# Weighting the expert results as they leave PSUM and adding them by accumulating gathers in the tail of a decoder layer

## The diff under test

Every expert's result rows are multiplied by their gate as they leave PSUM. For that the gates are computed at the start of the expert stage, stored to device memory (`gate_rows`), and for each expert the 96 rows of gates are gathered by token number (`gather_gates`). All sixteen experts' weighted rows are stored to `y_rows`, whose row 0 is zero. The matrix `hot`, its transposition and the TensorE spreading of the last expert are gone. The tail is eight indirect gathers with `compute_op=ALU.add` straight into `x_sb`: four with each token's lower row number, which wait for the first fifteen experts, and four with the higher one, which wait for the sixteenth's store. The final norm of all four tiles runs on ScalarE (mean, squares, rsqrt) and VectorE (scaling), none on GpSimd.

```diff
-MAIN = (E - 1) * CAP
+YROWS = 1 + E * CAP
...
-    c[:, C_ROW:C_ROW + E] = CAP * np.arange(E) - 1
+    c[:, C_ROW:C_ROW + E] = CAP * np.arange(E)
...
-    y_rows = nc.dram_tensor("y_rows", [MAIN, D], F32, kind="Internal").ap()
+    y_rows = nc.dram_tensor("y_rows", [YROWS, D], F32, kind="Internal").ap()
+    gate_rows = nc.dram_tensor("gate_rows", [S, E], F32, kind="Internal").ap()
...
+        out_pieces = [(0, whole), (1, whole), (2, left), (2, right), (3, left), (3, right)]
...
+            sp.wait_ge(zero_ready, 1)
+            sp.dma_start(y_rows[0:1, :], zero_row).then_inc(zero_out, 16)
...
+            sp.wait_ge(gates_ready, 1)
+            sp.dma_start(gate_rows_v, gate_all.rearrange("p (t e) -> p t e", e=E)).then_inc(gates_out, 16)
             sp.dma_start(ln_gb[:, 0, :], ln2_g.broadcast_to([P, D])).then_inc(ln2_in, 16)
...
-                    sp.wait_ge(y_ready, e + 1)
-                    sp.dma_start(y_rows[bass.ds(e * CAP, CAP), :], y_sb[0:CAP, :]).then_inc(y_out, 16)
+                sp.wait_ge(y_ready, e + 1)
+                if ahead == 0:
+                    sp.wait_ge(y_half, 1)
+                sp.dma_start(y_rows[bass.ds(e * CAP + 1, CAP), :], y_sb[0:CAP, :]).then_inc(y_out, 16)
 
             experts(sp, expert)
...
-            sp.wait_ge(y_out, 16 * E)
-            sp.wait_ge(first_added, 3)
-            sp.wait_ge(acc_ready, NT - 1)
+            for t in range(NT):
+                sp.wait_ge(y_in[t], 32)
             sp.sem_inc(m_step["added"], 1)
...
-            sp.wait_ge(fin_pool, 1)
-            sp.dma_start(out_v[0], x_sb[:, 0, :]).then_inc(out_done[0], 16)
-            for n, (t, half) in enumerate(((3, 0), (3, 1), (2, 0), (2, 1))):
-                cols = slice(half * 512, (half + 1) * 512)
+            for n, (t, cols) in enumerate(out_pieces):
                 sp.wait_ge(fin_ready, n + 1)
                 sp.dma_start(out_v[t][:, cols], x_sb[:, t, cols]).then_inc(out_done[t], 16)
             for t in range(NT):
-                sp.wait_ge(out_done[t], 32 if t >= 2 else 16)
+                sp.wait_ge(out_done[t], 16 * sum(u == t for u, _ in out_pieces))
...
-                if ahead == 0:
-                    pe.wait_ge(hot_ready, 1)
-                    turn_hot(hot, xg_bank[0]).then_inc(hot_turned, 1)
-                    stay_awake(1, xg_bank[1])
...
             peak_rows = load_peak(pe)
-            pe.wait_ge(hot_act, 1)
-            stay_awake(12, xg_bank[0])
-
-            more_chunks(pe, peak_rows, more, lambda: pe.wait_ge(m_step["added"], ROUNDS + 1),
-                        lambda: pe.wait_ge(last_low, 2))
-            for half in range(2):
-                pe.wait_ge(last_low, half + 1)
-                mm = spread_half(last_yH, last_yL, hotT[0:CAP, 0:P], add_banks[0], half)
-            mm.then_inc(last_full, 1)
-            for t in range(1, NT):
-                spread_rows(last_yH, last_yL, hotT[0:CAP, t * P:(t + 1) * P], add_banks[t]).then_inc(last_full, 1)
+            more_chunks(pe, peak_rows, more)
 
...
 
-            def number_rows(e, b):
+            def number_rows(e, b, gathered=None):
                 dve.wait_ge(idx_full, e + 1)
+                if gathered is not None:
+                    dve.wait_ge(gates_in[b], gathered)
                 nc.vector.tensor_scalar(idx[b][0:CAP, :], idx_bank[0:CAP, 0:1], S / 2, None, ALU.add)\
                     .then_inc(idx_ready, 1)
...
+                then(nc.vector.tensor_tensor(gate_all, sg, chosen, ALU.mult))
+                then(nc.vector.tensor_reduce(gsum, by_tile(gate_all), AX.X, ALU.add))
+                then(nc.vector.reciprocal(gsum, gsum))
+                nc.vector.tensor_tensor(by_tile(gate_all), by_tile(gate_all),
+                                        gsum.unsqueeze(2).broadcast_to([P, NT, E]), ALU.mult).then_inc(gates_ready, 1)
+
             split_gates(0, 0)
+            weigh_choices()
             split_rows(0, 0)
             mark_slots(2, onehot[0]).then_inc(onehot_ready, 1)
             mark_slots(3, onehot[1]).then_inc(onehot_ready, 1)
...
             def place_choices():
 
                 then(nc.vector.tensor_scalar(inpair, posm, CAP + 0.5, None, ALU.is_lt))
-                then(nc.vector.tensor_tensor(by_tile(inpair), by_tile(inpair),
-                                             cst[:, C_ROW + E:C_ROW + 2 * E].unsqueeze(1).broadcast_to([P, NT, E]),
-                                             ALU.mult))
+                then(nc.vector.tensor_tensor(inpair, inpair, chosen, ALU.mult))
                 then(nc.vector.tensor_tensor(by_tile(rank), by_tile(posm),
                                              cst[:, C_ROW:C_ROW + E].unsqueeze(1).broadcast_to([P, NT, E]), ALU.add))
-                then(nc.vector.tensor_tensor(first, first, inpair, ALU.mult))
-                then(nc.vector.tensor_tensor(inpair, inpair, chosen, ALU.mult))
-
-            def find_results():
-                for k in range(2):
-                    if k == 1:
-                        then(nc.vector.tensor_tensor(first, inpair, first, ALU.subtract))
-                    then(nc.vector.tensor_tensor(tmp64, gate_all, first, ALU.mult))
-                    then(nc.vector.tensor_reduce(gates[:, NT * k:NT * k + NT], by_tile(tmp64), AX.X, ALU.add))
-                    then(nc.vector.tensor_tensor(tmp64, rank, first, ALU.mult))
-                    then(nc.vector.tensor_reduce(yrow_f[:, NT * k:NT * k + NT], by_tile(tmp64), AX.X, ALU.add))
+                then(nc.vector.tensor_tensor(rank, rank, inpair, ALU.mult))
+                then(nc.vector.tensor_reduce(yrow_f[:, NT:2 * NT], by_tile(rank), AX.X, ALU.max))
+                then(nc.vector.tensor_reduce(yrow_f[:, 0:NT], by_tile(rank), AX.X, ALU.add))
+                then(nc.vector.tensor_tensor(yrow_f[:, 0:NT], yrow_f[:, 0:NT], yrow_f[:, NT:2 * NT], ALU.subtract))
                 nc.vector.tensor_copy(yrow, yrow_f).then_inc(yrow_ready, 1)
 
             gates_silu = act_g[0:CAP, :]
 
-            number_rows(2, 0)
-            number_rows(3, 1)
+            number_rows(2, 0, 16)
+            number_rows(3, 1, 16)
 
             def expert(e, i, b, ahead):
                 if ahead == 3:
                     dve.wait_ge(idx_full, e + 2)
                     mark_slots(e + 3, onehot[1 - b]).then_inc(onehot_ready, 1)
-                if ahead == 2:
...
                     split_rows(e + 1, 1 - b)
                 if ahead == 2:
                     place_choices()
-                if ahead == 1:
-                    mark_slots(e + 1, hot).then_inc(hot_ready, 1)
-                    find_results()
                 if ahead >= 1:
                     split_gates(e + 1, 1 - b)
...
 
-                    number_rows(e + 3, 1 - b)
...
 
-            dve.wait_ge(ax_ready, NT)
-            def add_choice(t, k):
-                ins = nc.vector.scalar_tensor_tensor(out=x_sb[:, t, :], in0=(ya[t], yb[t])[k],
-                                                     scalar=gates[:, NT * k + t:NT * k + t + 1],
-                                                     in1=x_sb[:, t, :], op0=ALU.mult, op1=ALU.add)
-                if k == 0:
-                    done(ins)
-                else:
-                    ins.then_inc(acc_ready, 1)
-                    dve.wait_ge(acc_ready, t + 1)
+            dve.wait_ge(y_full, E)
+            dve.wait_ge(gates_in[1], 16 * (E // 2))
+            dve.wait_ge(y_out, 16 * E)
+            nc.vector.tensor_scalar(y_sb[0:CAP, 512:D], y_bank[1][0:CAP, :], gate_row[1][0:CAP, E - 1:E], None,
+                                    ALU.mult).then_inc(y_half, 1)
 
             peak_rows = load_peak(dve)
...
-                                        last_yH[0:CAP, cols].bitcast(F32), ALU.subtract).then_inc(last_low, 1)
...
+
+            def scale_g(t):
+
+                dve.wait_ge(mean_ready, NT + t + 1)
+                nc.vector.scalar_tensor_tensor(out=wbuf[:, t * D:(t + 1) * D], in0=x_sb[:, t, :],
+                                               scalar=nmean[:, t:t + 1], in1=ln_gb[:, 0, :], op0=ALU.add,
+                                               op1=ALU.mult).then_inc(scaled_g, 1)
+
+            def scale_rstd(t, cols):
+                first = t * D + cols.start
+                nc.vector.scalar_tensor_tensor(out=x_sb[:, t, cols], in0=wbuf[:, first:first + cols.stop - cols.start],
+                                               scalar=rstd[:, t:t + 1], in1=ln_gb[:, 1, cols], op0=ALU.mult,
+                                               op1=ALU.add).then_inc(fin_ready, 1)
+
+            dve.wait_ge(ln2_in, 32)
...
-                                               in1=ln_gb[:, 0, :], op0=ALU.add, op1=ALU.mult).then_inc(scaled_g, 1)
-
-            def scale_rstd(t, cols):
-                nc.vector.scalar_tensor_tensor(out=x_sb[:, t, cols], in0=x_sb[:, t, cols], scalar=rstd[:, t:t + 1],
-                                               in1=ln_gb[:, 1, cols], op0=ALU.mult, op1=ALU.add).then_inc(fin_ready, 1)
-
-            dve.wait_ge(ln2_in, 32)
-
```

(206 more changed lines are left out.)

30 lines of the change are left out of this document (2 added, 28 removed).

## The computation

```python
def route(x2, w_router, router_bias):
...
    _, idx = lax.top_k(jnp.where(in_group, sel, -jnp.inf), TOP_K)
    gate = jnp.take_along_axis(s, idx, axis=-1)
    gate = gate / jnp.sum(gate, axis=-1, keepdims=True)
    return jnp.sum(jax.nn.one_hot(idx, N_EXPERTS, dtype=jnp.float32) * gate[..., None], axis=1)

def moe_ffn(x, comb, w_gate, w_up, w_down):
...
    for e in range(N_EXPERTS):
        h = jax.nn.silu(x2 @ w_gate[e]) * (x2 @ w_up[e])
        out = out + comb[:, e:e + 1] * (h @ w_down[e]).astype(jnp.float32)
    return out.astype(x.dtype).reshape(B, S, D)

def reference(...):
...
        x = layer_norm(ALPHA * x + mix, ln1_g[l], ln1_b[l])
        comb = route(x.reshape(-1, D), w_router, router_bias)
        x = layer_norm(ALPHA * x + moe_ffn(x, comb, w_gate[l], w_up[l], w_down[l]), ln2_g[l], ln2_b[l])
```

## The kernel as it stood

| | us |
|---|---|
| median of 3 runs | 585.1 |
| lowest, highest | 581.81, 586.68 |
| the profiled execution: its time | 585.09 |
| the profiled execution: its span | 583.0 |

### One profiled run, no edit

The page is one execution under the profiler, slowest core; times in us unless marked ns, Lnnn a source line. Parts: engine busy times, 40 slices in busy tenths (PEclk is TensorE's granted clock), DMA queues, the critical chain, the costliest instruction groups (busy, mean ns, idle before and its releaser), DMA issues.

```text
span 583.0 us, 7382 instructions
## 1 busy us (share of the span) xinstructions
PE 533.0 (91%) x2672; PEld 390.9 (67%) x2672; DVE 413.8 (71%) x630; ACT 336.6 (58%) x499; POOL 95.5 (16%) x59
## 2 busy tenths in 40 slices
PE   5899999999999999588999999999999999998920
PEld 4467776877587888576777677777777776665710
DVE  3433544446653576765888988889888899988787
ACT  3333443435325235735877887877978778876371
POOL 0000000570000000013022220122210222000674
PEclk9999999999999999578999999999999999999975
DMA  8722220380007933379999999999999999970713
GB/s 274 219 72 74 72 74 7 109 319 1 1 1 279 411 142 108 147 259 353 350 378 382 386 397 359 378 388 401 398 373 387 386 401 410 376 302 15 245 70 144
DMA packets 39411, 143.51 MB, mean 246 GB/s; under 512 B 8244, under 2 KB 18612, under 8 KB 35288
## 3 DMA queue, kind: packets, MB, share of 16 engines
q1 hardware_dynamic: 36296, 132.14, 60.5%
q0 software_dynamic: 2944, 10.49, 5.7%
q10 hardware_dynamic: 144, 0.52, 0.2%
HBM read 133.05 MB, written 10.09 MB: 246 GB/s over the span
## 4 chain that ended last, share of the span: by engine, by line
PE 77%; DVE 8%; DMA 5%; issue 5%; ACT 2%; POOL 1%; SPq 0%; DVEq 0%; POOLq 0%; ACTq 0%
PE bank L953 9%; PE bank L692 5%; PE bank L941 5%; PE bank L945 5%; PE bank L697 5%; PE bank L942 5%; PE bank L693 5%; PE bank L1027 5%; PE bank L1028 5%; PE bank L980 5%; PE bank L959 4%; DMA wbuf<-in_w_up_dram 3%; PE bank L749 2%; PE bank L840 2%; PE bank L925 2%
## 5 line engine op out<-in xcount | busy, mean ns | idle before, releaser
L2060 POOL DMA_INDIRECT v_region<-x_rows,small x16 | 47.2, 2950 | 316.7 <-DVE small L1424 316.1
L1362 DVE TENSOR_TENSOR low_w<-wbuf,up_H 128x1024 fp32r<-128x1024 f32 x64 | 74.1, 1211 | 6.2 <-ACT up_H L1849 6.2
L1456 DVE TENSOR_TENSOR low_w<-wbuf,down_H 128x1024 fp32r<-128x1024 f32 x64 | 75.0, 1211 | 2.3 <-ACT down_H L1916 2.3
L1432 DVE TENSOR_TENSOR low_w<-wbuf,gate_H 128x1024 fp32r<-128x1024 f32 x64 | 74.1, 1219 | 0.0
L1849 ACT CAST up_H<-wbuf 128x1024 fp32r<-128x1024 f32 x64 | 62.3, 1050 | 11.2 <-DMA wbuf<-in_w_up_dram 11.2
L1849 ACT CAST gate_H<-wbuf 128x1024 fp32r<-128x1024 f32 x64 | 62.5, 1061 | 0.0
L1916 ACT CAST down_H<-wbuf 128x1024 fp32r<-128x1024 f32 x64 | 62.4, 1055 | 0.0
L692 PE MATMUL bank<-xT_H,in_H 128*128 128x512 f32 x128 | 53.0, 414 | 0.0
L1027 PE MATMUL bank<-up_H,xH 128*96 128x512 f32 x128 | 51.5, 402 | 0.0
L1028 PE MATMUL bank<-up_H,xL 128*96 128x512 f32 x128 | 51.2, 400 | 0.0
L941 PE MATMUL bank<-gate_H,xH 128*96 128x512 f32 x128 | 51.2, 400 | 0.0
(11 more groups left out here) (217 smaller groups left out, 1037.9 us busy)
## 6 DMA issues: line engine op xcount, KB each, us to landing
wbuf<-in_w_gate_dram SPq DMA_DIRECT2D x16, 2048.0 KB, 13.2
wbuf<-in_w_up_dram SPq DMA_DIRECT2D x16, 2048.0 KB, 17.3
wbuf<-in_w_down_dram SPq DMA_DIRECT2D x16, 2048.0 KB, 13.0
wbuf<-in_w_in_dram SPq DMA_DIRECT2D x10, 1024.0 KB, 6.0
y_rows<-mix_region SPq DMA_DIRECT2D x15, 384.0 KB, 12.3
x_sb<-in_x_dram SPq DMA_DIRECT2D x8, 512.0 KB, 6.1
wbuf<-in_w_o_dram SPq DMA_DIRECT2D x1, 4096.0 KB, 16.7
x_rows<-wbuf SPq DMA_DIRECT2D x4, 512.0 KB, 3.2
```

Of the source, the lines that this page charges most:

```text
L1362: nc.vector.tensor_tensor(up_L[b][:, c, :], up_w[b][:, c, :], up_H[:, c, :].bitcast(F32), ALU.subtract).then_inc(up_low, 1)
L1432: nc.vector.tensor_tensor(gate_L[b][:, c, :], gate_w[b][:, c, :], gate_H[:, c, :].bitcast(F32), ALU.subtract).then_inc(gate_low, 1)
L1456: nc.vector.tensor_tensor(down_L[b][:, c, :], down_w[b][:, c, :], down_H[c].bitcast(F32), ALU.subtract).then_inc(down_low, 1)
```

## Measured

New time over old: 1.0163, so slower.

| | before | after |
|---|---|---|
| median | 584.15 us | 593.97 us |
| lowest, highest | 581.81, 586.68 | 592.87, 596.24 |
| span of the profiled execution | 583.0 | 591.4 |

The ratio is 1.0163, 95% interval 1.013 to 1.0197: slower by 1.6%. The forecast was 578 us.

What follows compares the result with a forecast made beforehand. Experts were taken as bound by TensorE, the tail as a chain of VectorE, GpSimd and transfers. Terms -3 + 0.5 - 4.8, about -7 us, gave 578 us, range 571.5 to 584.

Steps and rivals of the forecast that it cites:

- The last experts gain 3 us: Last experts: marking `hot` and small steps of `find_results` on VectorE are removed, fewer remain in the expert before; 3 us off.
- The start costs 0.5 us: Start: VectorE waits for gathered gates before numbering rows, some 2 to 4 us later, mostly hidden behind TensorE; 0.5 us added.
- No term for experts 0 to 12: Expert loop: the forecast summed only start, last experts and tail, and gave these twelve experts no change in time.
- TensorE waits for almost nothing: Experts: they were taken as bound by TensorE, which hardly ever waits; no size was given.
- The tail gains 4.8 us: Tail after expert 15's evacuation: about 27 us instead of 31.8, so 4.8 us less.
- The norm: Tail: ScalarE takes 3.3 us per tile, 13 for four; last scaling on VectorE 2 us, its output 2 more.
- the way of the last rows through device memory: Tail: 0.7 us weighting, 3.3 from store issue to first gather, 5.65 to land; tile 0 whole about 10 us after TensorE.
- The rival of the prediction: Tail: accumulating gathers of about 6 us each without overlap, tail 36 us, end near 587; slower by over 1% got 0.07.

## Review

### Why the kernel became slower, and where the prediction failed

**The main cause.** The change makes VectorE wait, in `number_rows`, until the gates gathered with the old row numbers have landed, because both gathers read the same two index tiles. Those numberings stand in VectorE's instruction order ahead of the low parts of the down weights and of `hL` (the low part of the hidden rows), which TensorE's down projection needs. At the start VectorE waits 2.97 and 2.32 us there; in the loop (experts 0 to 12) five waits add up to 4.2 us, and TensorE, which before waited for nothing, waits 6.5 us in ten places. The chain is tight: GpSimd issues each gather of gates 2.06 us after the evacuation of an expert begins, VectorE, where nothing delays it, comes to the numbering 8.1 us after, and the gates landed 5.3 to 7.6 us after their issue. With only this wait moved (the gate gathers read a copy of the row numbers, made at the end of each expert where VectorE idles), the kernel took 585.12 us instead of 593.97, and experts 0 to 12 took 219.6 us instead of 224.4. The wait's share, read from the profiled executions, is 4.8 us in the loop and 2.7 at the start. About 2 us more went with an earlier full TensorE clock at the start (1.00 from 250 to 256 us, where the kernel after had 0.50 and 0.84) and not with the wait.

**The second cause.** The weighting made an expert's evacuation on ScalarE (its reading of the result rows out of PSUM) 1.26 us long instead of 1.07, and in the loop it started later. ScalarE's rounding of the next rows, VectorE's `xL`, its splits and `hL` follow in a chain. The kernel before had almost no slack there: `hL` was ready 11.96 us after an evacuation began (372.01 to 383.97), and the down projection, which has to wait for it, began 0.13 us later; where TensorE stands waiting in the kernel after, it is 0.10. So the delay goes through in full. With a plain copy instead (the weighting left out), and the wait kept, experts 0 to 12 took 221.1 us, 3.3 less; with both edits 216.5, against 215.3 before, and the kernel took 581.77 us. The last 1.2 us lie between the start of the down projection and the next evacuation, 0.1 us in a turn; their cause stays open.

Point by point:

- *The last experts gain 3 us.* Right in mechanism: VectorE's marking of `hot` and the small steps are gone. From the evacuation of expert 12 to that of expert 15 it is 51.6 us instead of 53.7, so 2.1 us. The fifteenth expert gained 2.7 (17.98 instead of 20.67), the fourteenth lost 0.6 (19.77 instead of 19.16). The longer evacuation is at most 0.2 of that, as it took 19.6 with a plain copy too; the rest was not traced.
- *The start costs 0.5 us, the wait for the gates being mostly hidden.* The wait was seen and its length was right (the second numbering came 4 us later), but it was not hidden: ahead of expert 0's up projection TensorE has the small matmuls that find the next rows (L910), which need the numbering before them to be read out, and it stood there for 5.1 us, where it had stood 2.0 before. Compared from the first numbering of rows to expert 0's evacuation, 36.9 us before and 39.7 after, it cost 2.7 us; in the span the start is only 2.4 us longer, as the first numbering itself came 0.3 us earlier.
- *No term for experts 0 to 12.* This is the step that failed. "TensorE waits for almost nothing" was read as room for more work beside it, but it also holds when VectorE arrives just in time. The same wait that was priced at the start stands in every turn of the loop, and the longer evacuation, too, was given no price. GpSimd was never late with the issue of the gates, but they had only 6.1 us to land among the weight transfers: in the seven turns in which they took 6.0 us or less there was no wait, in the five in which they took 6.4 to 7.6 there was. 9.1 us were lost, where the forecast had 0.
- *The tail gains 4.8 us.* It gained 1.0. The norm was priced well: ScalarE takes 3.1 us for a tile, 12.5 for four, against 13 forecast; the last scaling and output took 4.8 us, against 4. The term that was mis-sized is the way of the last rows through device memory: 3.3 us were taken from the store's issue to the first gather, and it took 6.5; the gather took 6.04 us, for which 5.65 were taken. The cause is the add in the gathers. The four that do not wait for the last expert's rows were issued from 551.91 on and still filled the DMA engines at 195 GB/s when the last store was issued at 561.49. With the same gathers without the add the rate was 336 GB/s, the store was followed by the gather after 3.2 us, and the tail took 26.0 us, within 1 us of the 27 forecast. The rival of the prediction (accumulating gathers that are slower than plain ones) was thus partly what happened, though each tile cost about 2.6 us of full engines (an estimate: its 512 KB at 200 GB/s) and not 6.

The traces count 4.19 MB for the eight gathers with and without the add, but they took 72.3% of the engines' time in the stretch from 551 to 583 us with it and 38.5% without. The Trainium skill, "DMA: Bandwidth & Descriptors", section "Rules for kernel authors", says that an accumulating DMA reads its destination and writes it later. That this reading is the added time would fit the two shares, but no run shows it by itself.

The balance of the profiled executions is then: start +2.4, experts 0 to 12 +9.1, last experts -2.1, tail -1.0, together +8.4 us, where the forecast had +0.5, 0, -3 and -4.8.

### What to carry to other kernels

When a change puts a new wait into a stage whose limiting engine never idles, look at the slack of the engines that feed it, not at its own idle time: here 0.19 us more on ScalarE cost 0.27 us in every expert. When a small tile gets a second reader with a long transfer, give that reader a copy of its own, taken where the writing engine idles. Price a gather with an add by the DMA engines' time and ask what else has to go through them, even when its own result is not needed yet.

### What the runs showed of the hardware

- Indirect gathers into SBUF with an add ran at 188 to 213 GB/s with the engines full; plain ones at 295 to 367 GB/s in the kernel before and in the run without the add. The issue of one on GpSimd took 1.53 to 1.61 us, against 0.94 to 1.04 in the run without the add.
- Issuing a gather of 96 rows of x while VectorE was splitting weights took 3.2 to 3.3 us in the kernel before. In the kernel after it took 9.8 us in three turns and 1.0 to 3.3 in the others, and it took 9.4 us in every turn from 306 us on in the run in which the gathers of the gates had their own row numbers:

```profile
361.46 9.44 POOL L1947 DMA_INDIRECT v_region<-x_rows,small  x1 [6.08 <-DVE small L1408]
```

  In the kernel after the three longest waits for the gates, 1.09, 0.98 and 1.45 us, all follow such an issue. The gather of the gates behind it does not go out later (2.06 us after the evacuation, as always), but the rows of x landed only 18 us after their issue (349.39 to 367.4 in one turn), and the gates landed 0.3 to 0.4 us behind them (367.7 in that turn). The Trainium skill, "SBUF — State Buffer", section "Who interferes with whom", says that a VectorE instruction with two inputs in SBUF contends with a GpSimd instruction that reads SBUF. VectorE's splits have two such inputs, but they run beside the 3.2 us issues as well, so this alone doesn't explain the difference, and it stays open.
- A multiplication by a column of gates on ScalarE took 0.68 us for 96x512 out of PSUM, a plain copy 0.58.
